# Interleaved border tiles in u, out and the last up stage, split statistics, and preloaded root tables in a two-layer hybrid decoder step

## What was changed

TensorE: in each head the first two `u` tiles (three in the first head), in each `out` stage the first two tiles, and in the last up stage the first three tiles (`g` 0, `v` 0, `g` 1) are multiplied together: for each feature tile `k` its matmuls for all of them, where before one tile took all eight `k` and then the next. The last `n2` and the last `f` statistics are split: 12 matmuls (feature tiles 0 to 5) stand ahead of the last `out` or `dn` tile, 4 behind it. ScalarE: every `root` begins with an `Ln` of one column into `spare`, ahead of its wait, so that the table is loaded there; the root of the final norm of units 3 and 4 stands one feature tile later in the tail, and so do its scales on VectorE. VectorE: in the out stage the last four `n1` scales stand ahead of `x_out` of tiles 6 and 7; the last norm's squares of tiles 6 and 7 stand behind their own `x_down`. The load of `cc` goes from SyncE's queue to the front of ScalarE's.

```diff
--- before.py
+++ after.py
@@ -207,6 +207,7 @@
     ones = A.new("ones", [128, 128], BF16)
     epsb = A.new("epsb", [128, 1])
     oneb = A.new("oneb", [128, 1])
+    spare = A.new("spare", [128, 1])
     psc2 = A.new("psc2", [128, 16])
     kk = A.new("kk", [128, NK])
     cc = A.new("cc", [128, CH])
@@ -458,7 +459,6 @@
     def sp_program(e):
         e.dma_start(out=sA[:], in_=ssmA_d[:, 0]).then_inc(s_inA, 16)
         e.dma_start(out=kk[:], in_=kvec_d).then_inc(s_kc, 16)
-        e.dma_start(out=cc[:], in_=cvec_d).then_inc(s_kc, 16)
         for m in (0, 1, 2, 6):
             e.dma_start(out=X[0][:, m, 0:TBP], in_=x_tT[m * 128:(m + 1) * 128, 0:TBP]).then_inc(s_x[0][m], 16)
         e.dma_start(out=sB[:], in_=ssmB_d[:, 0]).then_inc(s_inB, 16)
@@ -653,30 +653,42 @@
             else:
                 toep_tile(l, int(name[4]))
 
-        def stats(kind, u):
+        def stats(kind, u, part=-1):
             r = n_at[(kind, u)]
             n = half(u)
-            side(0, s_ln, r + 1)
-            side(1, s_ln, r + 1)
+            if part < 1:
+                side(0, s_ln, r + 1)
+                side(1, s_ln, r + 1)
             e.wait_ge(s_sqa, 6 * (r + 1))
-            e.wait_ge(s_sqd, 2 * (r + 1))
-            for m in range(KT):
+            for m in range(KT if part < 0 or part == 1 else 6)[6 if part == 1 else 0:]:
+                if m == 6:
+                    e.wait_ge(s_sqd, 2 * (r + 1))
                 for hi in range(2):
                     ins = e.matmul(pside[:, hi, 0:n], lhsT=ones[:], rhs=sq[:, m, hi * n:hi * n + n], start=m == 0, stop=m == KT - 1)
-            ins.then_inc(s_pst, 1)
+            if part != 0:
+                ins.then_inc(s_pst, 1)
 
 
         def head(v, ffn):
             n = half(v)
             r = n_at[("n1", v)]
-            for c in range(8):
-                if c == 2 and ffn >= 0:
+            first = 3 if v == 0 else 2
+            wts = [weights("u", v, c // 2, 256) for c in range(first)]
+            pts = [main("u", v, c) for c in range(first)]
+            for k in range(KT):
+                e.wait_ge(s_h, 8 * r + k + 1)
+                for c in range(first):
+                    for hi in range(2):
+                        ins = e.matmul(pts[c][:, hi, 0:n], lhsT=wts[c][:, k, (c % 2) * 128:(c % 2) * 128 + 128], rhs=h1[:, k, hi * n:hi * n + n],
+                                       start=k == 0, stop=k == KT - 1)
+                    if k == KT - 1:
+                        ins.then_inc(s_pu, 1)
+            for c in range(first, 8):
+                if c == 2:
                     stats("n2", ffn)
                 wt = weights("u", v, c // 2, 256)
                 pt = main("u", v, c)
                 for k in range(KT):
-                    if c == 0:
-                        e.wait_ge(s_h, 8 * r + k + 1)
                     for hi in range(2):
                         ins = e.matmul(pt[:, hi, 0:n], lhsT=wt[:, k, (c % 2) * 128:(c % 2) * 128 + 128], rhs=h1[:, k, hi * n:hi * n + n],
                                        start=k == 0, stop=k == KT - 1)
@@ -776,16 +788,27 @@
                 glu(v, m, "z1")
                 if m == 0 and v - 1 >= NBLK:
                     stats("f", v - 1)
-            for m in range(KT):
-                wt = weights("out", v, m // 2, 256)
-                pt = main("out", v, m)
-                for k in range(KT):
-                    if m == 0:
-                        e.wait_ge(s_mg, 8 * v + k + 1)
+            wt = weights("out", v, 0, 256)
+            pts = [main("out", v, m) for m in range(2)]
+            for k in range(KT):
+                e.wait_ge(s_mg, 8 * v + k + 1)
+                for m in range(2):
                     for hi in range(2):
-                        ins = e.matmul(pt[:, hi, 0:n], lhsT=wt[:, k, (m % 2) * 128:(m % 2) * 128 + 128], rhs=mg[:, k, hi * n:hi * n + n],
+                        ins = e.matmul(pts[m][:, hi, 0:n], lhsT=wt[:, k, m * 128:m * 128 + 128], rhs=mg[:, k, hi * n:hi * n + n],
                                        start=k == 0, stop=k == KT - 1)
-                ins.then_inc(s_po, 1)
+                    if k == KT - 1:
+                        ins.then_inc(s_po, 1)
+            for m in range(1, KT):
+                if m > 1:
+                    wt = weights("out", v, m // 2, 256)
+                    pt = main("out", v, m)
+                    if m == KT - 1 and v + 1 == NU:
+                        stats("n2", v, 0)
+                    for k in range(KT):
+                        for hi in range(2):
+                            ins = e.matmul(pt[:, hi, 0:n], lhsT=wt[:, k, (m % 2) * 128:(m % 2) * 128 + 128], rhs=mg[:, k, hi * n:hi * n + n],
+                                           start=k == 0, stop=k == KT - 1)
+                    ins.then_inc(s_po, 1)
                 if m == (1 if v else 3) and v + 1 < NU:
                     stats("n1", v + 1)
                 if m == 2 and v == NBLK - 1:
@@ -823,9 +846,29 @@
                 head(v, u)
                 bin_piece(v, 0)
             else:
-                stats("n2", u)
-
-            for j in range(FT):
+                stats("n2", u, 1)
+
+            if v == NU:
+                wts = [weights("up", u, j, 256) for j in range(2)]
+                pts = [main("g", u, 0), main("v", u, 0), main("g", u, 1)]
+                e.wait_ge(s_hh, u + 1)
+                for k in range(KT):
+                    e.wait_ge(s_h, 8 * r + k + 1)
+                    for i in range(3):
+                        wk = wts[i // 2][:, k, 128:256] if i == 1 else wts[i // 2][:, k, 0:128]
+                        for hi in range(2):
+                            if i == 1:
+                                ins = e.matmul(pts[i][:, hi, 0:n], lhsT=wk, rhs=h2[:, k, 2 + hi * n:2 + hi * n + n], start=k == 0, stop=k == KT - 1)
+                            else:
+                                ins = e.matmul(pts[i][:, hi, 0:n + 2], lhsT=wk, rhs=h2[:, k, hi * n:hi * n + n + 2], start=k == 0, stop=k == KT - 1)
+                        if k == KT - 1:
+                            ins.then_inc(s_pg, 1)
+                p_v = main("v", u, 1)
+                for k in range(KT):
+                    for hi in range(2):
+                        ins = e.matmul(p_v[:, hi, 0:n], lhsT=wts[1][:, k, 128:256], rhs=h2[:, k, 2 + hi * n:2 + hi * n + n], start=k == 0, stop=k == KT - 1)
+                ins.then_inc(s_pg, 1)
+            for j in range(2 if v == NU else 0, FT):
                 wt = weights("up", u, j, 256)
                 p_g = main("g", u, j)
                 if j == 0:
@@ -849,6 +892,8 @@
 
             for m in range(KT):
                 pt = main("dn", u, m)
+                if m == KT - 1 and v == NU:
+                    stats("f", u, 0)
                 for k in range(FT):
                     f = FT * m + k
                     if f % 16 == 0:
@@ -863,7 +908,7 @@
                         ins.then_inc(s_pdw, 1)
             if v < NU:
                 tail(v)
-        stats("f", NU - 1)
+        stats("f", NU - 1, 1)
 
 
     def act_program(e):
@@ -943,6 +988,7 @@
         def root(kind, u):
             r = n_at[(kind, u)]
             n = half(u)
+            e.activation(out=spare[:], in_=oneb[:], func=AF.Ln).then_inc(s_rl, 1)
             e.wait_ge(s_pst, r + 1)
             if r > 0:
                 e.wait_ge(s_h, 8 * r)
@@ -1025,7 +1071,7 @@
                 if v > 0 or m >= AHEAD:
                     gate_out(v, m, 0)
                     gate_out(v, m, 1)
-                if m == 0 and v - 1 >= NBLK:
+                if m == 1 and v - 1 >= NBLK:
                     root("f", v - 1)
                 if m >= 6 and v + 1 < NU and v > 0:
                     for i in range(3):
@@ -1040,6 +1086,7 @@
             for m in range(6):
                 square("n2", v, m)
 
+        e.dma_start(out=cc[:], in_=cvec_d).then_inc(s_kc, 16)
         for m in (3, 4, 5, 7):
             e.dma_start(out=X[0][:, m, 0:TBP], in_=x_tT[m * 128:(m + 1) * 128, 0:TBP]).then_inc(s_x[0][m], 16)
         setup(0)
@@ -1047,7 +1094,6 @@
         for m in range(6):
             square("n1", 0, m)
         turn_sines(0)
-        e.activation(out=tini[:, 0, 0:1], in_=oneb[:], func=AF.Ln).then_inc(s_rl, 1)
         root("n1", 0)
         masked_c(0)
         turn_cosines(0)
@@ -1598,18 +1644,21 @@
                         setup_product(1, 1, m, "B")
                     if m >= 2 and m < 6:
                         setup_product(1, (m - 2) // 2, m % 2, "C")
-                if v - 1 >= NBLK and m in (1, 2):
+                if v - 1 >= NBLK and m in (2, 3):
                     for i in range(4):
-                        scale("f", v - 1, 4 * (m - 1) + i)
+                        scale("f", v - 1, 4 * (m - 2) + i)
                 if v + 1 < NU and m == 6 and v > 0:
                     square("n1", v + 1, 6)
                     square("n1", v + 1, 7)
             for m in range(KT):
+                if v + 1 < NU and m >= 6 and v > 0:
```

(8 more changed lines are left out.)

## The computation

```python
def rmsnorm(x, g):
    y = xf * lax.rsqrt(jnp.mean(xf * xf, axis=-1, keepdims=True) + RMS_EPS)
    return y * g
# DEPTH = 2, D_MODEL = 1024, D_FF = 2816
for l in range(DEPTH):
    h = rmsnorm(x, norm1_g[l])
    proj = h @ w_in[l]                      # u_pool 512 | u_ssm 512 | gates 2 x 1024
    y_pool, hp = pool_mixer(u_pool, ...)    # causal means over 2/4/8/16 tokens
    y_s, hr, hi = ssm_mixer(u_ssm, ...)     # diagonal complex SSM
    y_ssm = glu_out(y_s, w_glu[l])
    x = x + (gate_pool * y_pool + gate_ssm * y_ssm) @ w_out[l]
    h2 = rmsnorm(x, norm2_g[l])
    up = h2 @ w_up[l]                       # gate half g, value half v
    x = x + (gelu(causal_dwconv3(g)) * v) @ w_down[l]
y = rmsnorm(x, norm_f_g)
```

## Baseline

| what | value |
|---|---|
| median of 3 runs | 1766.15 us |
| profiled execution: its own time | 1767.34 us |
| its span, slowest core | 1765.7 us (all cores 1758.5 to 1765.7) |
| TensorE matmul busy | 1649.1 us, 93% |
| VectorE busy | 1102.0 us, 62% |
| ScalarE busy | 574.1 us, 33% |
| GpSimd busy | 183.3 us, 10% |
| granted TensorE clock, mean | 0.978 |
| share of TensorE in the chain that ended last | 76% (VectorE 11%, issue 4%, DMA 3%, ScalarE 3%) |

### Profiler output for the unedited kernel

How to read it: one execution, slowest core, us unless ns; L and a number is a source line. 1 busy time by engine, 2 the same in 40 slices (tenths; PEclk the granted TensorE clock), 3 DMA queues, 4 the chain that set the end, 5 groups by cost and what they waited for, 6 DMA issues and landing times.

```text
span 1765.7 us, 31355 instructions; the slowest of 8 cores (1758.5 to 1765.7 us)
## 1 busy us (share of the span) xinstructions
PE 1649.1 (93%) x11616; PEld 1059.0 (60%) x11616; DVE 1102.0 (62%) x1567; ACT 574.1 (33%) x744; POOL 183.3 (10%) x350
## 2 busy tenths in 40 slices
PE   4949999999999999899999999999999999989996
PEld 2625566666666665566666666666566666646664
DVE  7776588345588578568734468735558854656632
ACT  4713333113333225533302433322333322323321
POOL 1001010110011110001011001111001111101110
PEclk8969999999999999999999999999999999989998
DMA  9708666995666798375599576686966677735663
GB/s 185 127 17 158 102 108 108 152 197 109 110 119 108 129 198 165 62 121 99 101 186 200 79 120 107 101 145 111 198 103 117 108 124 138 154 68 97 109 116 96
DMA packets 123251, 218.75 MB, mean 124 GB/s; under 512 B 64288, under 2 KB 64928, under 8 KB 123040
## 3 DMA queue, kind: packets, MB, share of 16 engines
q0 software_dynamic: 49824, 167.79, 57.7%
q1 hardware_dynamic: 70400, 47.20, 10.4%
q10 hardware_dynamic: 2880, 1.76, 0.4%
HBM read 357.36 MB, written 19.41 MB: 213 GB/s over the span
## 4 chain that ended last, share of the span: by engine, by line
PE 76%; DVE 11%; issue 4%; DMA 3%; ACT 3%; SPq 2%; DVEq 0%; ACTq 0%; POOLq 0%
PE pm L837 16%; PE pm L859 15%; PE pm L842 15%; PE pm L734 10%; PE pm L681 6%; PE pm L750 5%; PE pm L786 4%; PE pside L665 2%; SPq L487 2%; DVE cb L1142 2%; DVE T L1139 1%; ACT Toep L914 1%; DVE h L1142 1%; DVE X L1142 1%; DMA X<-scrx 1%
## 5 line engine op out<-in xcount | busy, mean ns | idle before, releaser
L837 PE MATMUL pm<-h,wr 128*128 128x346 bf16 (+1 forms) x2112 | 340.2, 312 | 10.1 <-DVE a_ff L1139 4.8
L842 PE MATMUL pm<-h,wr 128*128 128x344 bf16 (+1 forms) x2112 | 335.1, 310 | 0.0
L859 PE MATMUL pm<-a_ff,wr 128*128 128x344 bf16 (+1 forms) x2112 | 311.5, 310 | 0.2 <-DMA wr<-down_tiles 0.2
L1142 DVE SCALAR_TENSOR_TENSOR cb<-pm,vecs,cb 128x688 f32<-128x688 f32 (+1 forms) x264 | 247.8, 938 | 102.4 <-ACT cb L1099 63.5
L837 PEld LDWEIGHTS pm<-h,wr 128*128 128x128 bf16 x2112 | 200.8, 97 | 125.8 <-issue 19.9
L842 PEld LDWEIGHTS pm<-h,wr 128*128 128x128 bf16 x2112 | 205.6, 97 | 109.2
L859 PEld LDWEIGHTS pm<-a_ff,wr 128*128 128x128 bf16 x2112 | 206.1, 98 | 104.0 <-issue 0.5
L734 PE MATMUL pm<-h,wr 128*128 128x344 bf16 (+1 forms) x1536 | 243.6, 313 | 4.3 <-ACT tz L1024 3.0
L1115 ACT ACTIVATE cb<-cb 128x688 f32<-128x688 f32 (+1 forms) x132 | 103.2, 782 | 309.1 <-DVE cb L1142 309.1
L734 PEld LDWEIGHTS pm<-h,wr 128*128 128x128 bf16 x1536 | 150.5, 98 | 85.1 <-issue 7.3
L1099 ACT ACTIVATE cb<-pm,vecs 128x688 f32<-128x688 f32 (+1 forms) x132 | 122.5, 928 | 107.8 <-PE pm L837 101.3
(11 more groups left out here) (170 smaller groups left out, 1312.1 us busy)
## 6 DMA issues: line engine op xcount, KB each, us to landing
wr<-up_tiles POOLq DMA_DIRECT2D x132, 512.0 KB, 5.3
wr<-down_tiles POOLq DMA_DIRECT2D x66, 512.0 KB, 7.2
wr<-gate_tiles POOLq DMA_DIRECT2D x48, 512.0 KB, 7.8
wr<-u_tiles POOLq DMA_DIRECT2D x24, 512.0 KB, 5.8
wG<-glu_tiles POOLq DMA_DIRECT2D x48, 256.0 KB, 11.3
wr<-out_tiles POOLq DMA_DIRECT2D x24, 512.0 KB, 6.2
scrx<-X SPq DMA_DIRECT2D x16, 344.0 KB, 10.8
X<-scrx SPq DMA_DIRECT2D x16, 344.0 KB, 21.0
```

Source lines behind the costliest of these rows:

```text
L837: ins = e.matmul(p_g[:, hi, 0:n + 2], lhsT=wt[:, k, 0:128], rhs=h2[:, k, hi * n:hi * n + n + 2], start=k == 0, stop=k == KT - 1)
L842: ins = e.matmul(p_v[:, hi, 0:n], lhsT=wt[:, k, 128:256], rhs=h2[:, k, 2 + hi * n:2 + hi * n + n], start=k == 0, stop=k == KT - 1)
L859: ins = e.matmul(pt[:, hi, 0:n], lhsT=wt[:, f % 16, :], rhs=a_ff[:, k, hi * n:hi * n + n], start=k == 0, stop=k == FT - 1)
L1142: return e.scalar_tensor_tensor(out=out, in0=a, scalar=s, in1=c, op0=op0, op1=op1)
```

## A guess before measuring

TensorE is busy for 93% of the span, so only its idle time and low clock can be won. Terms -7 -6 -1.5 -6 -2 -4 +4 = -22.5 us give 1743.7 us, taken as 1745 us for overlaps; range 1736 to 1755 us.

## Timing with the edit

Faster: a run takes 0.9% less time than it did.

The changed kernel takes 0.991 times the time of the kernel before (95% interval 0.9892 to 0.9929), 12.5 to 19.1 us less; the runs behind the ratio read 1749.58 and 1751.78 us, while two more, of 1877.92 and 2025.08 us, had one die at a lower clock on all four cores and tell nothing of the change. The profiled execution took 1749.58 us by its own time; its span is 1747.9 us, and the median span of its eight cores fell from 1762.8 to 1744.3 us.

What follows compares the result with a forecast made beforehand.

Steps and rivals of the forecast that it cites:

- heads 7 us, outs 6 us, first head 2 us: Interleaved tiles fill TensorE's waits: 7 us for `h1` at five later heads, 6 us for `mg` at six `out` starts, 2 us first head.
- the later final norm costs 4 us at the reload: Unit 3's final-norm scales go 7.4 us later; X's reload lands about 6 us later, second `out` tile fills 2 us: plus 4 us.
- moving the root takes away 1.5 us of the wait behind `tz`: Final norm's root one tile later removes the 3.0 us wait behind `tz`, of which 1.5 us was counted.
- the border of the last up stage gives 6 us: Last up stage: three tiles together save about 4 us, earlier statistics matmuls 1 us, hidden table load 1.28 us; 6 us counted.
- the end gives 2 us: Kernel's end: wins a table load and one square, 0.9 us; 2 us counted.
- the start gives 2 us for `cc` and 2 us for three tiles: Start: VectorE waits 6.70 us for `cc`, 2 us counted as rows of x bound the rest; first head's three interleaved tiles, 2 us.
- The strongest way to a slower kernel: Delayed reload queues behind weight loads, stops TensorE over 20 us, low clock afterwards, other gains small: 1771 us; chance of slower 0.03.

## Afterwards

### Why the prediction was right in sum, and wrong in three of its steps

The forecast was 1745 us, 21 us less than before; the kernel lost 0.9% of its time, about 16 us. Direction and size came out inside the range of 1736 to 1755 us, but through errors that partly cancelled. Times of stretches below are worked out from the median start of each stage over the eight cores.

**Main cause, shown.** The time was won by multiplying two border tiles together by feature tile, so that TensorE has two tiles' matmuls for each `h1` or `mg` tile that VectorE delivers. This alone, put into the kernel before with all else left, took 1744.49 us, 0.9877 times the time before (0.9859 to 0.9894), against 0.991 (0.9892 to 0.9929) for the whole change. TensorE's waits for `h1` at the heads fell from 13.3 to 4.0 us, and the 7.3 us for `mg` went to nothing.

**Step: heads 7 us, outs 6 us, first head 2 us, 15 us in sum. Right mechanism, too small.** With interleaving alone the five later heads gave 11.2 us, the six `out` stages 8.5 and the first head 2.8: 22.5 us. Three things were missed. The row of waits already listed 10.3 us at the five later heads, of which 7 were counted. A wait costs more than the engine's idle time in the row: an `out` stage listed 1.2 us and gave 1.5. And the head of unit 1 also ran at a low clock: there the granted clock before was 0.84 and 0.82 in two stretches of 5 us around four pauses of 0.30 to 1.96 us, and 18 matmuls took 4.21 us where another head took 2.85. Filled, that stretch showed 1.00, on all eight cores, and this head gave 3.4 us where the others gave 1.8 to 2.2. The Trainium skill, "TensorE: Matmul & The Clock Gate", section "HAM oscillation — how this bites in real kernels", describes a kernel in which the waits for DMA between bursts of matmuls send TensorE back to its lower clock level. The rows of this head agree in kind, with pauses for VectorE in place of the waits for DMA.

**Left out: VectorE's new order in the out stage, a loss of 2.7 us.** The prediction gave no price to the move of the last four `n1` scales ahead of the last two `x_out`. `x_out` of tile 6 frees the PSUM buffer that the second `u` tile of the interleaved head needs before its first matmul, so TensorE waited four times for it, 3.5 us. With the old order back the waits were gone, and the three borders (an `out` stage with the next head) where nothing else differs gained 0.8 to 1.0 us each.

**Step: the later final norm costs 4 us at the reload. Right mechanism; the price depends on the rest of the kernel, 3 to 7 us.** The scales stand one feature tile later, so do the stores that free X, and so does the load behind them: VectorE's wait for it rose from 4.6 to 8.5 us. With root and scales back in their old place, and the changed kernel otherwise left, it was 4.0 us, and the tail and border of unit 4 took 7 us less. In a kernel that had the other two costly parts put back as well, the same move gave 3.1 us there. What failed was the 2 us to be filled by the second `out` tile: TensorE did not stand at `mg` but ahead of the whole stage, because the buffer of the first `out` tile is freed by VectorE's merge into `tp`, which stands behind the squares that wait for the load. It stood there before the change too, 2.0 to 6.2 us on the eight cores; after, it was 3.1 to 7.4 us (median 5.9 against 3.2). Nothing could be filled, and on the slowest core, after 5.3 us of idle time, 32 matmuls took 6.74 us instead of about 4.9, with a granted clock of 0.83 in a stretch of 20 us.

**Step: moving the root takes away 1.5 us of the wait behind `tz`. Wrong cause.** The two waits fell from 1.5 to 1.05 us each, and the tail of unit 5 gained 0.4 us. With the root back in its old place, ahead of the tail's second feature tile, but its table still loaded early, they fell to 0.25 us each and that tail gained 1.3 us. What removes the wait is the table load made early, while ScalarE waits for the statistics. At the later place the statistics are long done, the load has nothing to hide under, and ScalarE is held up by it.

**Step: the border of the last up stage gives 6 us. Wrong, nearly nothing.** Of this, 2.3 us were counted for the early statistics and the hidden table load, and they did pay: the last `out` stage, with the wait behind it, gave 3.4 us, 1.5 of it from its own interleaving. The two were not run apart. The 4 us for three tiles together did not come: the up stage grew by 1.8 us, and by 0.5 and 0.7 us in two kernels with the same code there. The prediction counted how fast three tiles run, not what the fourth needs. There are three PSUM buffers; three tiles made together end together, and the fourth waits for the whole chain of the first: ScalarE 0.94 us, then VectorE 2.01 us and more. It waited 3.15 us on every core, and on seven of eight it then ran at a lower clock, on the slowest core in 3.88 us instead of 2.57. With two tiles together the third ran under that chain, the wait was 1.0 to 1.5 us, the fourth took 2.57 us, and the first four tiles took 14.4 us; with three they took 16.4, with none 15.3.

**Step: the end gives 2 us. Right.** It gave 1.8 us: 1.28 us is the table load, which no longer stands in the chain, and 0.6 us the square that now runs ahead of the last `x_down`. The Trainium skill, "ScalarE: Activation LUTs", section "What ACT_TABLE_LOAD costs", gives 1283 ns for the load, and every one in the traces is 1.28 us; the page adds a drain of some 1380 ns for each switch of set, and here no such time stands before or behind the load (ScalarE's next instruction starts 0.01 us after it), so the gain is that of the load alone. The 12 statistics matmuls that went ahead of the last `dn` tile cost 1.8 us there and saved about 1.7 us behind it.

**Step: the start gives 2 us for `cc` and 2 us for three tiles. Half right.** Three interleaved tiles gave 2.4 us. `cc` gave nothing: it landed 2.0 us after its issue instead of 10.5, and VectorE's phases began 7 us earlier (5.65 instead of 12.61 us), but VectorE then waited 8.51 us for x. The first head began 0.3 us later, and 0.5 us later in the kernel with interleaving alone, where `cc` had not moved. That the cc load itself delays x was not run by itself.

**Outside the forecast:** the up and dn stages of unit 1 are 1.7 us shorter in the medians. This is a difference between cores rather than a gain of the code: before, four cores stood 1.1 to 3.4 us at the wait for `gyT` ahead of the tail of unit 2, after only one did, and the cores without that wait took 164.4 us before and 164.7 to 165.3 after. Why fewer cores meet it was not tested.

The strongest way to a slower kernel that was named, the late reload stopping TensorE for over 20 us, did not come: the stop was 5.3 us on the slowest core and 7.4 at most. The three costly parts put back together brought 1735.99 us, 0.9823 times the time before (0.9807 to 0.9839), which confirms that together they are a loss. One by one they are worth 16.6 us on the median core, together 11.7. The shortfall lies in the tail and border of unit 4 and in the last up stage, which also scatter with unchanged code; how much of it is scatter and how much is one wait standing in for another stays open.

### What to carry to other kernels

Where one engine hands over a tile at a time, let TensorE work on two output tiles at once at that border; but keep one PSUM buffer of the ring out of the group, as the tile behind the group needs the first one's buffer, and see which instruction frees the buffers that the group takes up before its first matmul. Put a preloaded table where its engine waits anyway. Before work that ends in a store is moved later, follow the buffer to the load that waits for it. And before a difference of 1 or 2 us in a stage is put down to an edit, look at all cores, and at the same stage of kernels in which its code did not change.

### What the runs showed of the hardware

A pause can cost twice, but not on every core. The 5.3 us stop ahead of one `out` stage was followed by 32 matmuls in 6.74 us instead of 4.9, and on all eight cores of that kernel they took 6.2 to 7.7 us. The 3.15 us wait in the last up stage was followed by 16 matmuls in 3.88 us instead of 2.57 on the slowest core; on one core of the same kernel, and on six of eight of the kernel with VectorE's old order, the same wait was followed by the same 16 in 2.57 us. The 1.0 to 1.5 us wait in the same place left them at 2.57 us on all eight. On four of eight cores of the changed kernel the first four up tiles took 17.2 to 17.9 us and on the other four 15.5 to 15.6, with the same code.
